# The first weight chunk on ScalarE's queue, and six warm-up products for eight

### What is the reference?

```python
h = rms_norm(x, rg_norm[0])                # mean of squares over the 1024 channels, times a gain
proj = h @ w_in                            # (256, 1024) @ (1024, 2048)
xb, gate = proj[..., :1024], proj[..., 1024:]
xb = causal_depthwise_conv(xb, conv_w, conv_b)
y = rg_lru(xb, ...)                        # gates, decays, scan over the positions
x = x + (y * silu(gate)) @ w_out
...                                        # attention layer, final rms_norm
```

### What does the change do?

The five loads of X0 move from SyncE's queue, where they alternated with those of the input, to ScalarE's queue, behind its load of the constants and ahead of its table load. SyncE issues the input's five pieces one behind the other, and then X1's. The helper `from_first` moves out of SyncE's block, and WARM goes from 8 to 6.

```diff
-WARM = 8
+WARM = 6
...
+        def from_first(at, words):
+            return first[at * P:(at + words) * P].rearrange("(p c) -> p c", p=P)
...
             for c, (a, b) in enumerate(FIRST):
                 at, words = slice(a * T, b * T), (b - a) * T
                 sp.dma_start(xt[:, at], from_first(2 * a * T, words)).then_inc(x_in[c], 16)
-                sp.dma_start(raw[0][:, at], from_first(2 * a * T + words, words)).then_inc(x0_in[c], 16)
             load(1)
...
             act.dma_start(cg[:, :], consts).then_inc(c_in, 16)
+
+            for c, (a, b) in enumerate(FIRST):
+                words = (b - a) * T
+                act.dma_start(raw[0][:, a * T:b * T], from_first(2 * a * T + words, words)).then_inc(x0_in[c], 16)
             nwarm = 0
```

More of the change, by code:

```diff
@@ L191, in _ @@
         def _(sp):
-            def from_first(at, words):
-                return first[at * P:(at + words) * P].rearrange("(p c) -> p c", p=P)
             def load(n):
```

### Where does the old version spend its time?

How to read it: one execution, slowest core, us unless ns; L and a number is a source line. 1 busy time by engine, 2 the same in 40 slices (tenths; PEclk the granted TensorE clock), 3 DMA queues, 4 the chain that set the end, 5 groups by cost and what they waited for, 6 DMA issues and landing times.

```text
span 216.3 us, 4009 instructions
## 1 busy us (share of the span) xinstructions
PE 208.7 (96%) x1594; PEld 198.1 (92%) x1594; DVE 168.2 (78%) x229; ACT 139.4 (64%) x216; POOL 14.1 (7%) x38
## 2 busy tenths in 40 slices
PE   7899999999999999999999999999999999999990
PEld 3699999999999999999999999999999999998870
DVE  1787997878997799899969998899418899537433
ACT  4793997999896985936288907770048640385353
POOL 4587000000000000000000000000000000000000
PEclk9999999999999999999999999999999999999999
DMA  6999959750365079801459749942930615000005
GB/s 164 345 418 431 394 194 367 297 195 3 130 258 195 2 235 377 360 3 42 103 148 373 266 120 426 344 147 56 423 138 0 219 37 198 14 0 0 3 0 194
DMA packets 11810, 41.20 MB, mean 190 GB/s; under 512 B 2064, under 2 KB 5264, under 8 KB 8080
## 3 DMA queue, kind: packets, MB, share of 16 engines
q1 hardware_dynamic: 11504, 40.64, 51.6%
q10 hardware_dynamic: 288, 0.31, 0.4%
HBM read 37.66 MB, written 1.05 MB: 179 GB/s over the span
## 4 chain that ended last, share of the span: by engine, by line
PE 93%; DMA 2%; SPq 1%; issue 0%; DVE 0%; ACT 0%; DVEq 0%
PE work L323 68%; PE acc L323 25%; DMA raw<-first 2%; SPq L221 1%; SPq L222 1%; DVE xt L1114 0%; PE work L486 0%; ACT rms L829 0%; ACT gs L825 0%; DVE rinv L1112 0%; DVEq L1111 0%
## 5 line engine op out<-in xcount | busy, mean ns | idle before, releaser
L323 PE MATMUL work<-hhi,whi 128*128 128x256 f32 x304 | 86.3, 284 | 0.0
L323 PE MATMUL work<-hlo,whi 128*128 128x256 f32 x304 | 84.3, 277 | 0.0
L323 PE MATMUL work<-hhi,wlo 128*128 128x256 f32 x304 | 84.2, 277 | 0.0
L847 DVE TENSOR_TENSOR wlo<-raw,whi 128x2048 fp32r<-128x2048 f32 (+2 forms) x35 | 70.8, 2042 | 5.1 <-ACT whi L584 4.4
L584 ACT ACTIVATE whi<-raw 128x2048 fp32r<-128x2048 f32 (+2 forms) x35 | 59.5, 1719 | 1.9 <-DMA raw<-w 1.8
L323 PEld LDWEIGHTS work<-hhi,whi 128*128 128x128 f32 x304 | 57.3, 188 | 0.5 <-issue 0.2
L323 PEld LDWEIGHTS work<-hlo,whi 128*128 128x128 f32 x304 | 57.2, 188 | 0.2
L323 PEld LDWEIGHTS work<-hhi,wlo 128*128 128x128 f32 x304 | 57.1, 188 | 0.0
L323 PE MATMUL acc<-yhi,whi 128*128 128x256 f32 x64 | 17.9, 280 | 0.0
L323 PE MATMUL acc<-yhi,wlo 128*128 128x256 f32 x64 | 17.8, 279 | 0.0
L323 PE MATMUL acc<-ylo,whi 128*128 128x256 f32 x64 | 17.8, 279 | 0.0
(11 more groups left out here) (118 smaller groups left out, 321.0 us busy)
## 6 DMA issues: line engine op xcount, KB each, us to landing
raw<-w SPq DMA_DIRECT2D x29, 1024.0 KB, 6.3
rr<-w_r SPq DMA_DIRECT2D x4, 512.0 KB, 5.9
raw<-first SPq DMA_DIRECT2D x7, 256.0 KB, 5.9
xc<-rr SPq DMA_DIRECT2D x48, 24.0 KB, 2.4
raw<-w SPq DMA_DIRECT2D x2, 512.0 KB, 7.0
xt<-sq SPq DMA_DIRECT2D x16, 64.0 KB, 2.0
xt<-first SPq DMA_DIRECT2D x3, 256.0 KB, 5.1
out_t<-xt SPq DMA_DIRECT2D x3, 256.0 KB, 2.3
```

The lines of the kernel that those rows point to most:

```text
L323: return pe.matmul(o, w_, x_, start=start, stop=stop, skip_group_check=True)
L847: tt(wlo[s][:, piece(n, c)], raw[n % NRAW][:, piece(n, c)], f(whi[s])[:, piece(n, c)], ALU.subtract)\
```

### How long did it take before?

| | before |
|---|---|
| median of 3 runs | 218.88 us (218.59 to 219.09) |
| profiled execution, its own time | 218.14 us |
| its span in the profile | 216.3 us |
| PE busy, share of the span | 208.7 us, 96% |
| DVE busy | 168.2 us, 78% |
| ACT busy | 139.4 us, 64% |
| DMA moved | 41.20 MB, mean 190 GB/s |
| granted TensorE clock, mean | 0.998 |

### What was expected?

The prediction took the kernel's end to follow the start of TensorE's X1 stream, set by VectorE's first subtraction behind ScalarE. Sum: 218.88 - 0.6 = 218.3 us, with nothing for the warm-up products; range 217.8 to 219.1 us.

### What happened to the run time?

The edit cost 0.70% of the run time.

| | before | after |
|---|---|---|
| median | 218.75 us (218.59 to 219.09, 4 executions) | 220.06 us (219.75 to 220.32, 4 executions) |
| ratio to before | | 1.0070, 95% interval 1.0049 to 1.0092 |
| profiled execution, its own time | 218.14 us | 219.75 us |
| its span | 216.3 us | 217.7 us |
| time less span, in that execution | 1.8 us | 2.05 us |

The change made the kernel 0.7% slower. Run once more on another occasion, it gave 1.0071 (1.0043 to 1.0099). Executions more than 1.5% above the fastest of their kernel are left out of all means, medians, ranges and ratios: two of twelve with four warm-ups and two of ten with one.

A forecast was written before the change was run, and what follows sets the result against it.

The forecast's parts named there:

- The two products "add nothing": Start of TensorE's program: the two warm-up products saved, about 0.40 us each, only free TensorE before the first input is ready.
- That handover, not X0's landing, is what must move: Start of X1's projection: VectorE's first subtraction moves from 12.03 to near 11.4 us; TensorE's stream follows, 0.6 us sooner.
- ScalarE's part: ScalarE's start: six issues end near 3.5 us, table load and activation near 5.0, ready for fourth piece at 8.05 us.
- the 3.3 us behind the fourth piece: ScalarE and VectorE before X1: the 3.33 us from 8.70 to 12.03 us stay, so the subtraction starts near 11.4 us.
- The strongest way to slower: TensorE idles near 5 to 6.6 us; 24 slow products into X1 cost 2.7 us less slack; 220.5 us; slower 0.16.

### Why was the prediction wrong?

The forecast was 218.3 us, 0.6 us faster, from 217.8 to 219.1 us; measured were 220.06 us, 1.3 us slower. The change costs time because two warm-up products are missing; the moved loads alone cost nothing. With the five loads moved and eight warm-ups kept, the kernel took 218.12 us beside 218.08 us before (ratio 0.9992, 0.9975 to 1.0010); with six it took 219.51 us (1.0071, 1.0043 to 1.0099). With the loads left as they were, six took 218.59 us (1.0020, 0.9997 to 1.0043), so most of the loss, perhaps all of it, comes only with both edits together.

**The two products "add nothing": wrong, and the main cause.** They act in two ways.

- *The program's length.* Shown. What lies outside the span was 1.8 us in every kernel with eight zero products, wherever they stood (means of 1.78 to 1.88 us), and 2.44 us in the changed kernel, two products and two weight loads shorter. In one execution of it a 16 KB block of instructions was fetched after the last instruction, near 218.2 us; the kernel before fetches its last block under work, between 204 and 208.5 us. That this fetch is the delay is argued from that one trace; that the length is the cause is shown by making it good: with two zero products put at TensorE's very end, behind all real work, outside the span were 1.82 us again, and the ratio fell from 1.0071 to 1.0022 (0.9993 to 1.0051). That is 0.6 us of the 1.3 to 1.4 us. The two kernels with six warm-ups and other queues (the old ones, or three of X0's pieces put back on SyncE's) had 2.02 and 2.04 us outside, so how much a shorter program costs there differs, and the reason is open.
- *The start.* At one length of program, six products at the start gave spans 0.36 us above those of before (0.62 us with the other two in the wait for X0's second piece), four gave 1.19 us and one 1.10 us. For six with two at the end the time isn't clear of noise (ratio 0.9993 to 1.0051); with the two in the wait it is (1.0008 to 1.0052). With one warm-up product the cause is TensorE's clock, shown in the one execution profiled: twelve rows of X0 took 0.43 us each until near 12 us and X1 began at 15.36 us instead of 12.93 us. That is the lower of its two levels, 1.2 GHz; the rows at 0.20 to 0.22 us are the upper, 2.4 GHz. By the Trainium skill, "TensorE: Matmul & The Clock Gate", section "Part 1: The HAM clock gate (the "warmup" mystery)", the slow clock is the resting state and activity releases it; that trace agrees. For the step from eight to six it is argued only: the profiled executions with six had the upper level from the second piece's products on, at 6.9 us at the latest, and X1 at 12.6 to 13.5 us, so none shows a late rise that costs time. The run with the queues moved and eight warm-ups kept the lower level longer, until 6.4 us, and lost nothing. A rival isn't excluded: with the loads moved, TensorE could take X0's third piece at 7.82 us in one execution and at 8.39 us in another, and that later piece makes X1 late by itself.

**"That handover, not X0's landing, is what must move": wrong.** The step said that VectorE's first subtraction of X1, forecast 0.6 us sooner, would bring TensorE's stream forward by as much. ScalarE's part came out: its queue of issues, its late table load and the 3.3 us behind the fourth piece put the subtraction at 11.55 us for a forecast 11.4 us. TensorE didn't follow, for three reasons.

- *The handover held TensorE up by only 0.17 us.* In the trace of before X0's last row begins at 12.73 us and X1 0.20 us later; where X1's parts are ready in time, X1 begins 0.03 us after that row. X0's fourth piece had let TensorE go on at 9.39 us, as the chain of waits of before says, and by those rows X0's products would have kept it until 12.76 us whatever VectorE did. X0's landing had to move too, and for 0.6 us it had to move by more than 0.4 us.
- *X0 lands later on another queue.* Put beside the input and no longer in turn with it, X0's third piece let TensorE go on at 8.39 us and not at 6.63 us; from there X0's products alone last 5.1 us, and X1 began at 13.49 us. Even with eight warm-ups, the third piece at 7.82 us and the subtraction at 11.01 us, X1 began at 12.92 us instead of 12.93 us; that the two agree so closely is luck.
- *A lead at the start isn't yet a lead at the end.* With the queues moved and eight warm-ups, TensorE was 0.9 us ahead of the kernel before by 78 us and then waited 0.74 us for another of VectorE's subtractions, until 79.01 us.

**The strongest way to slower** said that with less warm-up and ScalarE late TensorE would work at its lower level into X1, and the kernel would end near 220.5 us. The number is near the 220.06 us measured, but that is luck: in both profiled executions of the changed kernel TensorE was at its upper level from 5.9 and 6.9 us on, long before X1. It gave that little weight, took no account of how much this varies between executions (with four warm-ups, spans from 216.3 to 219.4 us), and had no term for the program's length.

**What stays open.** In the profiled executions of before and after, 0.91 us of the difference arose between 67 and 145 us, where TensorE was never idle and its products for a stretch, from 79 to 107 us, came 118 ns apart instead of 113 ns. The stretch was in four of the ten traces: the changed kernel, the old loads with six warm-ups, and the changed kernel with two products at the end or in the wait. It was in neither trace with eight at the start, but also not in the changed kernel's second trace, nor with three pieces of X0 put back, nor with four or one at the start. So it isn't bound to the change in each execution; whether fewer warm-ups make it likelier, one trace a kernel can't say. It may be much of the 0.36 to 0.77 us inside the span that six warm-ups with the loads moved cost. The kernel before has such a stretch as well, from 56 to 79 us.

### What carries over to other kernels?

Ask of every load that is moved to a second queue what it took turns with, and when the last consumer of the *delayed* side ends. Of a wait that is to be shortened, ask how soon the next one ends: here 0.17 us behind the first. Warm-up work isn't idle time to be trimmed up to the first input: what follows it (here waits of up to 1.0 us for the second piece) may decide how much of it is wanted, which no run here settled, and the price is paid in some executions only, so one trace doesn't show it. Before a small difference is explained by the work, compare the time with the span: if it lies outside, look at the number of instructions, and pad the program back to its old length as a test.

### What did the runs show of the hardware that was not expected?

- Four of TensorE's instructions fewer cost 0.6 us outside the span in the changed kernel (2.44 against 1.80 us; 0.2 us with the loads as before), and four meaningless ones at the end bought it back (1.82 us).
- The granted clock stood at 1.00 in the profile's stretches from 1.3 us on in all these traces, also where the rows came 0.43 us apart; in the first microseconds the rows' pace says more than that column.
- The same 654 products, with no wait, took 76.34 us in one execution and 77.25 us in another.
- With the second queue in use, which piece is late depends on what stands in the other queue: with two large pieces of X0 on ScalarE's queue, X0's second piece (128 KB), back on SyncE's queue, was used only from 6.65 us instead of 5.4 us.
